# A hybrid recurrent block on one core: mixer modulation in eight pieces beside the first pair's projections, and the sixth column group beside the output projection

### What is the reference?

```python
m_lat = split(silu(c) @ w_ada + b_ada, 6)            # shift, scale, gate of the mixer; the same of the FFN
m_ctx = split(silu(c_ctx) @ w_ada + b_ada, 6)
a_lat = rms_norm(x, norm_mix) * (1 + m_lat[1]) + m_lat[0]
a_ctx = rms_norm(ctx, norm_mix) * (1 + m_ctx[1]) + m_ctx[0]
# mixer, 16 heads of 128: q, v, g from a @ w_in; z from a @ w_f[0], a @ w_f[1]
# f = lb + (1 - lb) * sigmoid(clip(z)); key = 1 - f; a gated recurrence in two directions
y = (rms_norm(o_forward + o_backward, o_norm) * silu(g)) @ w_o
h = x + m_lat[2] * y
f = rms_norm(h, norm_ffn) * (1 + m_lat[4]) + m_lat[3]
out = rms_norm(h + m_lat[5] * ((silu(f @ w_gate) * (f @ w_up)) @ w_down), final_norm)
```

### What does the change do?

The 64 blocks of the mixer's modulation are cut in another way: eight pieces, each of 256 shift columns and the same 256 scale columns over the whole depth, of eight blocks each; 6 of the 64 blocks are direct and 58 are split. The tokens are loaded and turned first. Twelve blocks precede chunk 0; the other 52 go four at a time beside chunks 0 to 12 of the first pair, whose VQ and Z chunks now alternate, so that piece e feeds the depth rows 2e and 2e+1. The blocks have six raw buffers and three for their hi parts, apart from the ring. The sixth column group of the other modulation goes from beside the G chunks to beside the output projection; the first group begins at chunk 14 where it began at chunk 9. The diff, cut to its core:

```diff
+MHI = 3
+FIRST = 12
+C_B = 0
+
+
+def mod_direct(n):
+
+    return n in (0, 1, 3, 5, 10, 11)
+
+
+SPLIT_MOD = [n for n in range(64) if not mod_direct(n)]
+
+
+def mod_blocks(ck):
+
+    return list(range(FIRST + 4 * ck, min(FIRST + 4 * ck + 4, 64)))
+
...
             tasks = [(j, 4 * g + off) for j, off in tasks_at(p) if 4 * g + off >= 0]
-            yield C_B + g * BODY + p, kind, 2 * g + p // 16, p % 8, tasks
+            if g == 0 and p < 16:
+                yield C_B + p, ("VQ", "Z")[p % 2], 0, p // 2, tasks
+            else:
+                yield C_B + g * BODY + p, "Z" if p % 16 >= 8 else "VQ", 2 * g + p // 16, p % 8, tasks
...
+                if ck < C_G:
                     pr, r = divmod(ck - C_B, 16)
+                    if pr == 0:
+                        r = r // 2 + 8 * (r % 2)
...
+            def load_mod(n):
+
+                if n >= MRAW:
+                    sp.wait_ge(s_du, n - MRAW + 1)
+                e, j = divmod(n, 8)
+                for m in range(2):
+                    sp.dma_start(dslot[n % MRAW][:, m * 512:(m + 1) * 512].rearrange("p (k n) -> p k n", k=2),
+                                 wmod[:, 2 * j:2 * j + 2, m * D + e * 256:m * D + (e + 1) * 256]).then_inc(s_dir[n % MRAW], 16)
+
+            sp.dma_start(brow[0:96, :], b_ada[0].rearrange("(k p) -> k p", p=P)).then_inc(s_vrow, 16)
+            sp.dma_start(vrow[R_ONORM:R_ONORM + 1, :], o_norm).then_inc(s_vrow, 16)
+            for t in range(4):
+                sp.dma_start(xin[:, t, :], crows[t] if t < 2 else xrows[t - 2]).then_inc(s_x[t], 16)
+            for n in range(8):
+                load_mod(n)
...
+                if ck == 1:
+                    for n in range(8, FIRST):
+                        load_mod(n)
+                elif ck >= 2:
+                    for n in mod_blocks(ck - 2):
+                        load_mod(n)
                 load(ck)
-                if ck == C_B + 4:
+                if ck == C_B + 14:
                     sp.dma_start(keep[:, :], keep_in).then_inc(s_keep, 16)
                     sp.dma_start(masks[:, :], masks_in).then_inc(s_keep, 16)
-                for i in ada_blocks(ck - 1) if ck <= C_WO else ada_blocks(ck):
+                for i in ada_loads(ck):
                     load_ada(i)
                 if ck == C_G:
...
+                if j >= MHI:
+                    act.wait_ge(s_du, SPLIT_MOD[j - MHI] + 1)
+                if j == MHI - 1:
+                    act.wait_ge(s_ms, 1)
+                act.activation(mhi[j % MHI][:, :], dslot[n % MRAW], ACT.Copy).then_inc(s_mh, 1)
+
+            def mod_rows(e):
+                act.wait_ge(s_du, 8 * (e + 1))
+                if e:
+                    act.wait_ge(s_at, e)
+                act.activation(arow, mod_bank(e)[0:4, :], ACT.Copy).then_inc(s_ar, 1)
...
-                if ck > C_B + KD // 2:
-                    hi(ck + 1)
-                if kind == "Z" and r == 0:
+                if u == 0 and kind == "VQ":
+                    for n in mod_blocks(ck):
+                        mod_hi(n)
+                if u == 0 and kind == "Z" and r < 7:
+                    for n in mod_blocks(ck)[:3]:
+                        mod_hi(n)
+                    modulate(2 * r + 2)
+                    modulate(2 * r + 3)
+                    for n in mod_blocks(ck)[3:]:
...
-                    nm = vec[:, R_NMIX + 8 * half:R_NMIX + 8 * half + 8]
-                    dve.scalar_tensor_tensor(out=scl[:, 0, ks], in0=modc[:, 1, ks], scalar=1.0, in1=nm, op0=ALU.add,
-                                             op1=ALU.mult)
-                    dve.scalar_tensor_tensor(out=scl[:, 1, ks], in0=mod[:, 1, ks], scalar=1.0, in1=nm, op0=ALU.add,
-                                             op1=ALU.mult).then_inc(s_mod, 1)
+
+            def mod_lo(n):
+                if mod_direct(n):
...
                 dve.tensor_tensor(v, ada_sum(e)[:, 0:8], bias[:, o:o + 8], ALU.add).then_inc(s_av, 1)
 
             for ck, kind, u, r, tasks in positions():
-                if ck > C_B + KD // 2:
-                    lo(ck + 1)
+                if u == 0 and kind == "VQ":
+                    for n in mod_blocks(ck):
+                        mod_lo(n)
+                    if r < 5:
+                        x_norm(6 + 2 * r)
+                        x_norm(7 + 2 * r)
+                if u == 0 and kind == "Z" and r < 7:
+                    for n in mod_blocks(ck)[:3]:
+                        mod_lo(n)
+                    modulation(r + 1)
+                    a_lo(2 * r + 2)
+                    a_lo(2 * r + 3)
+                    for n in mod_blocks(ck)[3:]:
...
-                                     op0=ALU.add, op1=ALU.mult).then_inc(s_mod, 1)
+                for i in ada_blocks(C_WO + k):
+                    ada(i)
             for k in range(KD):
                 lo(C_WO + KD + k)
+                for e in ada_ends(C_WO + KD + k - 1):
+                    add_modulation(e)
+                for i in ada_blocks(C_WO + KD + k):
+                    ada(i)
                 if k == 1:
                     dve.wait_ge(s_gb, 16)
                     dve.wait_ge(s_xb, 32)
                 if 1 <= k < 5:
                     residual(0, k - 1)
+            dve.wait_ge(s_av, 6)
+            dve.scalar_tensor_tensor(out=sclf[:, :], in0=mod[:, 4, :], scalar=1.0, in1=vec[:, R_NFFN:R_NFFN + KD],
+                                     op0=ALU.add, op1=ALU.mult).then_inc(s_mod, 1)
             lo(C_FF)
...
+                pe.wait_ge(s_md, 3 * e - 1)
+            w = dslot[n % MRAW].rearrange("p (s k n) -> p s k n", s=2, k=2)
+            if mod_direct(n):
+                pe.wait_ge(s_dir[n % MRAW], 32 * (n // MRAW + 1))
+            else:
+                i = SPLIT_MOD.index(n)
+                pe.wait_ge(s_ml, i + 1)
+                wl = dlow[n % MRAW][:, :].rearrange("p (s k n) -> p s k n", s=2, k=2)
+                wh = mhi[i % MHI][:, :].rearrange("p (s k n) -> p s k n", s=2, k=2)
+            for k in range(2):
+                first, end = j == 0 and k == 0, j == 7 and k == 1
+                if mod_direct(n):
+                    last = pe.matmul(mod_bank(e)[0:4, :], csd[:, 2 * j + k, :, :].rearrange("p i s -> p (i s)"),
+                                     w[:, :, k, :], start=first, stop=end, skip_group_check=True)
+                else:
+                    cc = cs4[:, 2 * j + k, :, :].rearrange("p i s -> p (i s)")
+                    pe.matmul(mod_bank(e)[0:4, :], cc, wh[:, :, k, :], start=first, stop=False, skip_group_check=True)
+                    last = pe.matmul(mod_bank(e)[0:4, :], cc, wl[:, :, k, :], start=False, stop=end, skip_group_check=True)
+            last.then_inc(s_du, 1)
...
+            for i in range(KD):
+                turn_x(i)
+            pe.wait_ge(s_one, 1)
+            pe.wait_ge(s_rs, 6)
+            pe.wait_ge(s_xe, KD)
+            pe.matmul(bank[2][:, :], ones[:, :], zt[:, 0, 0, :], start=True, stop=True).then_inc(s_ms, 1)
+            for n in range(FIRST):
+                mod_block(pe, n)
+                if n == 8:
+                    turn_rows(pe, 0)
...
+                    if u == 0 and i < 2:
+                        for n in mod_blocks(ck)[2 * i:2 * i + 2]:
+                            mod_block(pe, n)
+                    if u == 0 and i == 4 and r < 7:
+                        turn_rows(pe, r + 1)
...
+                    if u == 0 and i >= 3:
+                        for n in mod_blocks(ck)[i - 3:i - 2]:
+                            mod_block(pe, n)
...
+                    for e in ada_ends(C_WO + KD * half + k):
+                        sum_modulation(e)
...
-ADA_ENDS = (34, 54, 82, 102, 131, 150)
+ADA_ENDS = (34, 54, 82, 102, 131)
+WO_ADA = (2, 3, 5, 6, 8, 9, 11, 12, 14, 15, 22, 23, 24, 25, 26, 27)
 
 
 def ada_chunk(i):
 
 
     e, k = divmod(i, KD)
+    if e == 5:
+        return C_WO + WO_ADA[k]
     if e >= 6:
         return C_FF + 12 + 80 * (e - 6) + 5 * k
-    begin = ADA_ENDS[e - 1] + 1 if e else KD // 2 + 1
+    begin = ADA_ENDS[e - 1] + 1 if e else 14
     return C_B + begin + k * (ADA_ENDS[e] - 2 - begin) // (KD - 1)
...
+def ada_loads(ck):
+
+    if ck < C_WO:
+        return ada_blocks(ck - 1)
+    return (ada_blocks(ck - 1) if ck == C_WO else []) + ada_blocks(ck)
```

More of the change, by code:

```diff
@@ L48 @@
 BODY = 32
[L51 to L67, removed]
+MRAW = 6
+MHI = 3
[6 more added lines that the diff above has]
+    return list(range(FIRST + 4 * ck, min(FIRST + 4 * ck + 4, 64)))
 C_G = C_B + GROUPS * BODY
@@ L182, in build @@
                  + [arena[:, 4 * D + 2 * P + i * CW:4 * D + 2 * P + (i + 1) * CW] for i in range(3)])
+        dlow = ([over(f"dlow{i}", "work", KD * TT + i * CW, [P, CW]) for i in range(3)]
+                + [over(f"dlow{i + 3}", "arena", 4 * D + 2 * P + i * CW, [P, CW]) for i in range(3)])
+        mhi = [over("mhi0", "zt", 2 * TT, [P, CW]), over("mhi1", "aacc", 0, [P, CW]), over("mhi2", "zt", 0, [P, CW])]
         ident = sb("ident", [P, P])
@@ L198, in build @@
```

(171 more changed lines are left out.)

136 lines of the change are left out of this document (26 added, 110 removed).

### What did one profiled run look like?

How to read it: one execution, slowest core, us unless ns; L and a number is a source line. 1 busy time by engine, 2 the same in 40 slices (tenths; PEclk the granted TensorE clock), 3 DMA queues, 4 the chain that set the end, 5 groups by cost and what they waited for, 6 DMA issues and landing times.

```text
span 1822.3 us, 25084 instructions
## 1 busy us (share of the span) xinstructions
PE 1774.7 (97%) x9791; PEld 1496.8 (82%) x9791; DVE 1263.6 (69%) x1977; ACT 899.5 (49%) x1279; POOL 0.2 (0%) x4
## 2 busy tenths in 40 slices
PE   7999999999999999999889989999999999999997
PEld 2268989898989898988789878888888888888886
DVE  6753879796979797978985575555555555555755
ACT  6762635354545454545446554444444444444554
POOL 0000000000000000000000000000000000000000
PEclk9999999999999999999999999999999999999998
DMA  9954645554544554445667557777777777655553
GB/s 381 409 199 139 196 128 156 155 175 124 156 132 137 170 174 129 141 148 150 205 195 262 186 152 216 221 237 224 224 216 238 222 222 230 217 196 194 192 193 127
DMA packets 178136, 353.82 MB, mean 194 GB/s; under 512 B 16929, under 2 KB 82786, under 8 KB 176994
## 3 DMA queue, kind: packets, MB, share of 16 engines
q1 hardware_dynamic: 177826, 352.18, 60.4%
q10 hardware_dynamic: 192, 0.05, 0.0%
HBM read 350.06 MB, written 2.11 MB: 193 GB/s over the span
## 4 chain that ended last, share of the span: by engine, by line
PE 85%; DVE 9%; ACT 2%; issue 2%; DMA 1%; SPq 0%; ACTq 0%; DVEq 0%
PE bank L1431 9%; PE bank L1433 9%; PE bank L1432 9%; PE bank L1307 8%; PE bank L1308 8%; PE bank L1309 8%; PE bank L1322 3%; PE bank L1323 3%; PE bank L1324 3%; PE bank L1451 3%; PE bank L1453 3%; PE bank L1452 3%; PE score L1511 2%; DVE rawlo L818 2%; PE score L1451 1%
## 5 line engine op out<-in xcount | busy, mean ns | idle before, releaser
L818 DVE TENSOR_TENSOR rawlo<-raw,whi 128x1024 fp32r<-128x1024 f32 x496 | 605.6, 1224 | 434.1 <-ACT whi L495 433.2
L495 ACT ACTIVATE whi<-raw 128x1024 fp32r<-128x1024 f32 x496 | 522.6, 1058 | 656.2 <-PE bank L1433 240.3
L1307 PE MATMUL bank<-ahi,whi 128*128 128x256 f32 (+1 forms) x1024 | 352.1, 344 | 10.8 <-DVE rawlo L818 10.6
L1308 PE MATMUL bank<-alo,whi 128*128 128x256 f32 (+1 forms) x1024 | 344.4, 336 | 0.0
L1309 PE MATMUL bank<-ahi,rawlo 128*128 128x256 f32 (+1 forms) x1024 | 344.4, 336 | 0.0
L1431 PE MATMUL bank<-whi,ahi 128*128 128x512 f32 x704 | 275.9, 392 | 1.8 <-DVE alo L1149 1.8
L1433 PE MATMUL bank<-whi,alo 128*128 128x512 f32 x704 | 274.5, 390 | 0.0
L1432 PE MATMUL bank<-rawlo,ahi 128*128 128x512 f32 x704 | 274.5, 390 | 0.0
L1307 PEld LDWEIGHTS bank<-ahi,whi 128*128 128x128 f32 x1024 | 194.4, 190 | 32.2 <-DVE rawlo L818 10.3
L1309 PEld LDWEIGHTS bank<-ahi,rawlo 128*128 128x128 f32 x1024 | 194.3, 190 | 20.2
L1308 PEld LDWEIGHTS bank<-alo,whi 128*128 128x128 f32 x1024 | 194.6, 190 | 19.0
(11 more groups left out here) (226 smaller groups left out, 2279.3 us busy)
## 6 DMA issues: line engine op xcount, KB each, us to landing
raw<-in_w_ada_dram SPq DMA_DIRECT2D x168, 512.0 KB, 4.3
raw<-in_ffn_w_gate_dram SPq DMA_DIRECT2D x88, 512.0 KB, 3.7
raw<-in_ffn_w_up_dram SPq DMA_DIRECT2D x88, 512.0 KB, 3.7
raw<-in_ffn_w_down_dram SPq DMA_DIRECT2D x88, 512.0 KB, 4.3
raw<-in_hg_w_in_dram SPq DMA_DIRECT2D x128, 256.0 KB, 3.7
raw<-in_hg_w_f_dram SPq DMA_DIRECT2D x128, 256.0 KB, 3.7
raw<-in_hg_w_in_dram SPq DMA_DIRECT2D x32, 512.0 KB, 4.8
raw<-in_hg_w_o_dram SPq DMA_DIRECT2D x32, 512.0 KB, 4.3
```

The lines of the kernel that those rows point to most:

```text
L495: act.activation(whi[:, ck % SPL, :], raw[:, q % RAW, :], ACT.Copy).then_inc(s_hi, 1)
L818: dve.tensor_tensor(low(ck), raw[:, SEQ["w", ck] % RAW, :], whi[:, ck % SPL, :].bitcast(F32), ALU.subtract).then_inc(s_lo, 1)
L1307: pe.matmul(dst, w, ah, start=start, stop=False, skip_group_check=True)
L1308: pe.matmul(dst, w, al, start=False, stop=False, skip_group_check=True)
```

### How long did it take before?

| | us |
|---|---|
| median of 3 runs | 1825.56 (1825.11 to 1826.02) |
| the profiled execution, its own time | 1824.11 |
| its span in the profile | 1822.3 |
| TensorE busy | 1774.7 (97%) |
| VectorE busy | 1263.6 (69%) |
| ScalarE busy | 899.5 (49%) |
| TensorE on the chain that ended last | 85% |
| VectorE on it | 9% |

### Faster or slower?

Change in run time: -0.35%.

| | us |
|---|---|
| after, median of 6 runs | 1818.62 (1815.37 to 1824.07) |
| before, median of 6 runs beside it | 1825.79 (1824.39 to 1826.86) |
| ratio of the two, 95% interval | 0.9965 (0.9955 to 0.9975) |
| the profiled execution after, its own time | 1815.37 |
| its span | 1813.6 |

The kernel became 0.35% faster by the ratio, some 6 us (the two medians differ by 7.2), where 1802 us was forecast. The profiled execution is the fastest of the six.

What follows compares the result with a forecast made beforehand. TensorE was taken to bound the first pair, loads the opening before it, and VectorE the G chunks until relieved. The sum was 1825.6 - 15 - 11 + 2 = 1801.6, predicted as 1802 us, range 1789 to 1818.

Steps and rivals of the forecast that it cites:

- the pieces beside the first pair: First pair: modulation overlaps it, so the pair ends near 175 us instead of 190, a gain of 15 us.
- relieving VectorE in the G chunks: G chunks: fifteen accumulations, 19.3 us, leave VectorE, so TensorE bounds; a gain of 11 us counted, at most 16.5.
- VectorE's busy share alone: Output projection: VectorE, busy 70.7 of 124 us, can take the moved accumulations at perhaps 2 us in bursts.
- the feared chain through three hi buffers: Modulation chunks, way to slower: 13 four-block chunks each wait 2 us or more, 26 in all; slower had chance 0.06.
- 16 us of work from TensorE: Up to the first pair's end: eighteen blocks go from direct to split, each saving TensorE 0.89 us, 16 us in all.
- its idle time at 13 us: Up to the first pair's end: TensorE idles 13 us, about as much as the 12 before.
- 162 us: TensorE work left up to the first pair's end after taking 16 us off 177.9.
- the 16.5 us: G chunks: upper limit of the gain once TensorE bounds there; scans keep some waits, so 11 us was counted.
- The direction: Whole kernel: faster by over 0.2% given chance 0.90, within 0.2% 0.04, slower 0.06.

### Why the prediction missed by 17 us

The forecast was a gain of 24 us: 15 from the pieces beside the first pair, 11 from relieving VectorE in the G chunks, less 2 for the output projection. In the profiles the terms are 9.3, 7.1 and 8.7, in sum 7.7; the medians differ by 7.2.

**The output projection, forecast at a cost of 2 us, measured at 8.7: this is the step that failed most.** The forecast judged by VectorE's busy share alone (70.7 of 124 us) that the projection can take the moved accumulations. The first 39 us of that window still belong to the G chunks; in the projection itself VectorE was busy for 56.2 of 96.9 us before and 74.3 of 105.6 after, so it did have the room. But its load was not what cost the time: with each of the group's accumulations cut to an eighth, the stretch still took 105.4 us instead of 105.6. Two other things did, in sum 8.0 us; the rest are small steps in between.

- The group's blocks take buffers of the same ring of seven as the projection's own blocks, so each of these is issued later. In both kernels the sixth chunk's block is issued right behind 3.5 MB of tokens, gate row and final weight in the same queue, and lands late: after 12.7 us before and 11.3 now, where the median block took 4.3 before. It used to be issued 16 us before its use, which covered that; now it was 11 us. TensorE waited 3.1 us, and its next matmuls ran at a reduced clock, which cost another 1.6. With only an eighth of each block loaded the wait was the same, so the bytes of the group were not it. With the group back beside the G chunks the lead was 16 us again and the wait gone. With the same blocks beside later chunks of the projection it was gone too, and the kernel took 0.9940 of the time before (0.9923 to 0.9957), where the change took 0.9965 (0.9955 to 0.9975). The Trainium skill says in "DMA: Bandwidth & Descriptors", section "Queues, rings and completion order", that on each DMA engine the descriptors of one issuing engine's row are consumed in ring order. By that rule the block waits for the rows, and the trace agrees: the two halves of the tokens, the gate row and the final weight landed at 969.3, 971.8, 974.2 and 975.6 us, and the block at 976.9.
- The column sums of the group (1.8 us on TensorE) moved along, and an addition that waits for them stood in VectorE's program ahead of a lo part that TensorE needed next: 1.5 us more. With the addition behind the loop that step fell from 6.04 to 4.42 us.

**The first pair, forecast at 15 us, measured at 9.3.** The mechanism held: within the pair TensorE is busy 132.7 of 135.1 us, and the feared chain through three hi buffers cost little, 5.0 us of waits for lo parts of the modulation in the whole kernel. Both sizes were off. The forecast took 16 us of work from TensorE, for 18 blocks split instead of direct, and left its idle time at 13 us, about as before. Up to the first matmul of pair 2 TensorE's busy time fell from 175.7 us to 30.14 + 132.73 = 162.9, by 12.8, and its idle time rose from 12.1 to 15.6, by 3.5; 13.3 of that lie in the opening before the first chunk. That 162 us were forecast for the work that is left, and 162.9 measured, is partly luck: the forecast started from 177.9 us, counted up to 190 us, where pair 2 starts at 187.8. A part of the missing 3.2 us is the clock, which was granted at 0.96 over the opening and at 1.00 before: from 38 us on the same matmuls stand 0.43 us apart instead of 0.23. How large that part is stays open.

**That opening also varies from run to run.** With the same opening the first VQ matmul came at 42.9, 42.9, 43.4, 45.6, 48.1 and 48.2 us in six profiles, that of the change and those of five variants that leave it alone. The early ones have one dip of the granted clock, between 35 and 45 us; the three late ones have another from 20 to 25 us (0.66 to 0.69 over 5 us). The kernel before has more work for TensorE there and shows 1.00 in every 5 us of its first 50. From the first VQ matmul to the last values matmuls of pair 8 the six profiles differ by 1.5 us only, so by then the gain is anything from 4.1 to 9.8 us: the 9.3 of the profile shown is near the top, and the first pair may have missed by as much as the output projection. The profile of the change is an early one and its fastest run; its median is 3.3 us above it, and its runs spread over 8.7 us where those before spread over 2.5. That the opening's clock makes this spread is likely, not shown: with TensorE's idle time there filled by transposes the dip from 35 to 40 us was still there (0.66), and the kernel took 0.9951 (0.9936 to 0.9965), which can't be told from the change itself.

**The G chunks, forecast at 11 us, measured at 7.1.** The mechanism was right: VectorE fell from 123.0 of 141 us to 105.6 of 133.6, and TensorE's waits there for lo parts of the weights fell from 10.6 to 3.6 us. The stretch gained 1.8 us of that only by handing the column sums on. The forecast put the gain at most of the 16.5 us by which TensorE's work fell short of the stretch, in a window that covers 90 of its 141 us. What remains idle on TensorE, 11.3 us, are the 3.6 for lo parts and, for the most part, waits along the last scans; the longest, for ScalarE's square ahead of the mean square, even grew from 2.2 to 3.8 us.

**The direction was right**, and it came from the pieces alone: with the sixth group put back where it was the kernel took 1819.94 against 1826.73 us, 0.9959 (0.9944 to 0.9974), no worse than with both parts. So the measured gain is that of the overlap, and the move returned in the output projection what it freed in the G chunks, as far as such intervals can tell (some 2 us). It was not lost for good: with the 3.5 MB issued in four parts between the projection's blocks and the addition behind the loop, all work kept, the kernel took 0.9936 (0.9920 to 0.9953), 12.6 us less than before.

### What carries over to other kernels?

Before moving work beside another stage, look not only at that stage's busy shares but at what its blocks displace: buffers of a shared ring are lead time, and a chunk issued four chunks ahead of its use instead of six can meet a burst of other loads that nobody noticed while the lead covered it. Place the guests behind such bursts (that gave back 4.6 of 5.7 us in the first half here), or issue the bursts in parts (2.4 of 5.7). And look in each engine's program for an instruction that waits for a far result and stands ahead of one that the bottleneck needs next.

### What did the runs show of the hardware?

- Load time in a busy queue is set by what was issued ahead: 512 KB of the same weight took 4.3 us in the median before, and 11.3 to 12.7 us right behind 3.5 MB in seven profiles, that of the kernel before among them. Whether TensorE waits for such a block is then a matter of its lead: at 11 us it waited 3.1, at 16 not at all.
- A wait of 3 us on TensorE in the midst of dense work was followed by matmuls 0.43 us apart instead of 0.23 for some 3 us. The granted clock of the 10 us around it was 0.85, where it was 1.00 before:

```profile
972.00:982.00 10.00, 7.04 (x26) 5.49 (x25) 3.99 (x5) 2.73 (x4) 0.00 (x0) 0.85 1.01 398
```

  So the wait cost half as much again as it lasted. The two levels of the clock are 1.2 and 2.4 GHz. The Trainium skill, "TensorE: Matmul & The Clock Gate", Part 1, says that the engine's default is the throttled state and activity releases it; this trace agrees, 0.43 against 0.23 us for the same matmul.
- Whether the clock falls behind a short wait differs from run to run. Behind the same wait of 1.5 us near the projection's end it was 0.66 to 0.69 over some 5 us in three profiles and 1.00 in two, which is 1.6 us of time.
- Without any change of code the same opening took 42.9 to 48.2 us in six profiles; a single profile of it can be off by as much as the effects discussed here.
